# Splitting every fourth gate product of two ConvFFNs into an fp32r high and an fp16 low part

### What does this kernel compute?

```python
def conv_ffn(h, past_f, w_up, conv_w, w_down):
    z = h @ w_up
    g, up = jnp.split(z, 2, axis=-1)
    gc, new_past_f = causal_dwconv(g, past_f, conv_w)
    return (jax.nn.silu(gc) * up) @ w_down, new_past_f

def trunk(...):
    for l in range(DEPTH):                       # DEPTH = 2
        h = rmsnorm(x, norm_mix[l])
        ...                                      # l = 0: mixer_ab, l = 1: mixer_c
        x = x + y
        h = rmsnorm(x, norm_ffn[l])
        y, pf = conv_ffn(h, past_f[l], w_up[l], conv_f_w[l], w_down[l])
        x = x + y
    return rmsnorm(x, norm_final), ...
```

### Which lines change?

Gate products with j % 4 == 3 (j = 3, 7, 11, 15, 19: five in each FFN, ten of 44) are computed as split products, with `w_hi` from ScalarE and `w_lo` from VectorE. ScalarE reads their low half, VectorE merges the two halves into `g_sum` and scales from there. ScalarE makes the `w_hi` of a unit ahead of its silu instead of behind it (the second one of a unit with a split gate stays behind). The fp16 half copies of the hidden tiles move from VectorE to GpSimd, behind the low part. The rings of `w_hi` and `w_lo` have six places instead of five, with highs five ahead instead of four. `c_gate` and `c_val` lie in buffers that the first layer has left.

```diff
+def split_gate(key):
+    return key[0] == "g" and key[2] % 4 == 3
+
+SPLIT_PRODUCTS = [key for key in ORDER if key[0] in SPLIT_KINDS or split_gate(key)]
...
-SPLIT_DEPTH = 5
-HIGHS_AHEAD, LOWS_AHEAD = 4, 2
+SPLIT_DEPTH = 6
+HIGHS_AHEAD, LOWS_AHEAD = 5, 2
...
-_READS = np.cumsum([2 if key[0] == "g" else 1 for key in ORDER])
+_READS = np.cumsum([1 if key[0] != "g" else 3 if split_gate(key) else 2 for key in ORDER])
...
+        g_sum = sbuf("g_sum", T)
-        c_gate = sbuf("c_gate", DEPTH3 * T)[:].rearrange("p (i n) -> p i n", i=DEPTH3)
-        c_val = sbuf("c_val", DEPTH3 * T)[:].rearrange("p (i n) -> p i n", i=DEPTH3)
+        c_gate, c_val = conv0, conv1
...
# TensorE
                 for j in range(1, FF):
-                    product(("g", l, j), main(NORM_AT[norm]), T - NORM_AT[norm])
+                    if split_gate(("g", l, j)):
+                        split_product(("g", l, j), x_split, x16)
+                    else:
+                        product(("g", l, j), main(NORM_AT[norm]), T - NORM_AT[norm])
...
# ScalarE
                 for j in range(FF):
                     q = UNIT0[l] + j
+                    if split_gate(("g", l, j)):
+                        read_low("g", l, j, scale=1 / W_SCALE)
                     tap0(q, cst("conv_f_w", 3 * (FF * l + j)), begin("up", l, j))
                     read_low("up", l, j)
+                    if split_gate(("g", l, j)):
+                        split_highs("g", l, j)
+                    elif j:
+                        split_highs("up", l, j)
                     act.wait_ge(conv_done, q + 1)
...
                     if j:
                         hidden_high(l, j - 1)
-                    if j:
+                    if split_gate(("g", l, j)):
                         split_highs("up", l, j)
...
# GpSimd
+            def hidden_half(l, j):
+                own = slice(begin("down", l), T)
+                nc.gpsimd.tensor_scalar(hidden16[:, j, own], result[:, (FF * l + j) % DEPTH3, own], F16_MAX, -F16_MAX,
+                                        ALU.min, ALU.max).then_inc(hid16_ready, 1)
...
                     if j:
                         hidden_low(l, j - 1)
+                        hidden_half(l, j - 1)
                 hidden_low(l, FF - 1)
+                hidden_half(l, FF - 1)
...
# VectorE
-            def hidden_half(l, j):
-                dve.wait_ge(result_ready, UNIT0[l] + j + 1)
-                own = slice(begin("down", l), T)
-                half(hidden16[:, j, own], result[:, (FF * l + j) % DEPTH3, own]).then_inc(hid16_ready, 1)
...
                 for m in range(KD):
                     for s in splits(LOWS_AHEAD, "down", l, m):
                         split_low(s)
-                        if SPLIT_SLABS[s] == FIRST_TILE["down", l, 0] // 8 + LOWS_AHEAD:
-                            hidden_half(l, FF - 1)
...
-                    out = read("g", l, j)
                     o = begin("g", l, j)
+                    if split_gate(("g", l, j)):
+                        high, low = read_split("g", l, j)
+                        out = g_sum[:, 0:T - o]
+                        dve.scalar_tensor_tensor(out, high, 1 / W_SCALE, low, ALU.mult, ALU.add).then_inc(evacuated, 1)
+                        dve.wait_ge(evacuated, emptied("g", l, j) - 2)
+                    else:
+                        out = read("g", l, j)
...
                     gap3(q, cst("state_f", 2 * at, 2))
+                    if split_gate(("g", l, j)):
+                        split_lows("g", l, j)
                     if j:
                         split_lows("up", l, j)
                     taps_and_factor(q, lambda k: cst("conv_f_w", 3 * at + k), H_SCALE, "up", l, j)
-                    if j:
-                        hidden_half(l, j - 1)
```

More of the change, by code:

```diff
@@ L128 @@
 F16_MAX = 65504.0
-SPLIT_PRODUCTS = [key for key in ORDER if key[0] in SPLIT_KINDS]
+def split_gate(key):
+    return key[0] == "g" and key[2] % 4 == 3
+SPLIT_PRODUCTS = [key for key in ORDER if key[0] in SPLIT_KINDS or split_gate(key)]
 SPLIT_SLABS = sorted({t // 8 for key in SPLIT_PRODUCTS
@@ L1343, in ffn @@
                                       ALU.mult).then_inc(evacuated, 1)
+                    at = FF * l + j
                     dve.wait_ge(evacuated, emptied("g", l, j) - 1)
-                    at = FF * l + j
                     gap3(q, cst("state_f", 2 * at, 2))
+                    if split_gate(("g", l, j)):
+                        split_lows("g", l, j)
                     if j:
```

### Where does the old version spend its time?

One profiled execution on the slowest core, in us unless ns is written; L12 is line 12 of the kernel. 1 busy time (PEld: TensorE's weight loads), 2 busy tenths in 40 slices (PEclk: granted clock), 3 DMA queues, 4 the chain that ended last, 5 costly groups with the idle time before them and its releaser, 6 DMA issues.

```text
span 363.1 us, 8925 instructions; the slowest of 8 cores (358.4 to 363.1 us)
## 1 busy us (share of the span) xinstructions
PE 344.2 (95%) x3112; PEld 325.8 (90%) x3112; DVE 289.3 (80%) x757; ACT 211.3 (58%) x469; POOL 163.4 (45%) x353
## 2 busy tenths in 40 slices
PE   6999999989999999999999999999999999999960
PEld 5895599989999999999999999999999999989960
DVE  0469996749988988899958897668988898989940
ACT  2456744735666565698973551543666556697710
POOL 1189991447753342412234544464744444421110
PEclk9999999999999999999999999999999999999995
DMA  7999999999999999999999999899999999994005
GB/s 201 316 343 320 348 308 280 259 293 313 322 334 302 309 309 303 305 322 342 336 324 288 319 301 321 239 288 321 328 329 326 302 327 297 329 311 168 1 2 60
DMA packets 30814, 102.99 MB, mean 284 GB/s; under 512 B 4561, under 2 KB 6225, under 8 KB 30674
## 3 DMA queue, kind: packets, MB, share of 16 engines
q1 hardware_dynamic: 28608, 100.49, 87.6%
q10 hardware_dynamic: 2162, 1.94, 2.6%
HBM read 101.57 MB, written 0.84 MB: 282 GB/s over the span
## 4 chain that ended last, share of the span: by engine, by line
PE 84%; DMA 7%; issue 2%; POOL 2%; DVE 1%; SPq 1%; ACT 0%; POOLq 0%; DVEq 0%; ACTq 0%
PE psum L414 37%; PE psum L465 25%; PE psum L474 12%; DMA ring<-slabs 7%; PE psum L546 4%; PE psum L430 3%; PE psum L444 2%; POOL x_split L961 1%; POOL sumsq L969 1%; DVE w_lo L1219 1%; PE psum L495 1%; SPq L371 0%; PE psum L504 0%; DVE xg L1396 0%; DVE xg L1361 0%
## 5 line engine op out<-in xcount | busy, mean ns | idle before, releaser
L414 PE MATMUL psum<-xg,ring 128*128 128x138 f32 (+3 forms) x1024 | 135.5, 286 | 1.5 <-DMA ring<-slabs 0.9
L1219 DVE SCALAR_TENSOR_TENSOR w_lo<-ring,w_hi 128x1024 f16<-128x1024 f32 x104 | 129.3, 1262 | 0.0
L414 PEld LDWEIGHTS psum<-xg,ring 128*128 128x128 f32 x1024 | 126.2, 190 | 3.3 <-DMA ring<-slabs 1.5
L743 ACT ACTIVATE w_hi<-ring 128x1024 fp32r<-128x1024 f32 x104 | 107.5, 1050 | 4.3 <-DMA ring<-slabs 2.3
L465 PE MATMUL psum<-x_split,w_hi 128*128 128x272 f32 (+1 forms) x464 | 72.9, 299 | 0.0
L465 PEld LDWEIGHTS psum<-x_split,w_hi 128*128 128x128 f32 x464 | 61.5, 188 | 0.0
L979 POOL TENSOR_TENSOR result<-silu,factor 128x104 f32<-128x104 f32 (+1 forms) x44 | 19.2, 437 | 75.0 <-ACT silu L836 67.0
L465 PE MATMUL psum<-hidden,w_hi 128*128 128x272 f32 (+1 forms) x264 | 43.1, 301 | 0.0
L779 ACT ACTIVATE conv_out<-conv_in,const 128x136 f32<-128x136 f32 (+1 forms) x52 | 20.9, 402 | 32.5 <-DVE conv_in L1241 31.3
L836 ACT ACTIVATE silu<-conv_out 128x138 f32<-128x138 f32 (+1 forms) x44 | 14.0, 319 | 41.3 <-DVE conv_out L1254 41.3
L474 PE MATMUL psum<-x,w_lo 128*128 128x136 f16 (+1 forms) x464 | 37.8, 223 | 0.0
(11 more groups left out here) (129 smaller groups left out, 468.3 us busy)
## 6 DMA issues: line engine op xcount, KB each, us to landing
ring<-slabs SPq DMA_DIRECT2D x188, 512.0 KB, 7.6
mix_w<-mix ACTq DMA_DIRECT2D x1, 828.0 KB, 10.3
hv<-xv_in SPq DMA_DIRECT2D x1, 768.0 KB, 11.8
x_all<-x_in SPq DMA_DIRECT2D x4, 168.0 KB, 7.4
ln_v_rows<-lnv ACTq DMA_DIRECT2D x1, 384.0 KB, 8.1
const<-consts ACTq DMA_DIRECT2D x1, 258.0 KB, 6.8
y<-xg SPq DMA_DIRECT2D x1, 201.0 KB, 5.2
y<-xg ACTq DMA_DIRECT2D x1, 201.0 KB, 6.6
```

The source lines that it names most:

```text
L414: last = nc.tensor.matmul(psum[:, bank(*key), 0:n], tile(FIRST_TILE[key] + k), rhs(k), start=k == 0, stop=k == ks - 1)
L743: nc.scalar.activation(w_hi[:, s % SPLIT_DEPTH, :], slab(n), ACT.Copy, scale=W_SCALE).then_inc(w_hi_ready, 1)
L1219: dve.scalar_tensor_tensor(w_lo[:, i, :], slab(SPLIT_SLABS[s]), W_SCALE, w_hi[:, i, :].bitcast(F32), ALU.mult, ALU.subtract).then_inc(w_lo ...
```

### What were the times without the change?

| | before |
|---|---|
| median of 3 runs | 364.84 us (364.12 to 365.98) |
| the profiled execution | 365.04 us; span of the slowest core 363.1 us (cores 358.4 to 363.1) |
| TensorE matmul, weight load | 344.2 us (95%), 325.8 us (90%) |
| VectorE | 289.3 us (80%) |
| ScalarE | 211.3 us (58%) |
| GpSimd | 163.4 us (45%) |
| HBM read | 101.57 MB, 282 GB/s over the span |
| chain that ended last | TensorE 84%, DMA 7%, issue 2%, GpSimd 2%, VectorE 1% |

### What happened to the run time?

Slower: a run takes 3.4% more time than it did.

The kernel after the change takes 377.71 us (median of 5 runs) where the kernel before takes 364.84 us: slower, ratio 1.034 (95% interval 1.030 to 1.038). The profiled execution's span is 374.4 us on its slowest core, 363.1 us before. (On one later chip most executions, of the kernel before too, ran with one die at a lower granted clock, about 0.91; the last two experiments ran there, and their totals are to be read by ratio or not at all.)

What follows compares the result with a forecast made beforehand. TensorE was taken to pace the gate and up loops of both ConvFFNs; of 4.2 us saved by ten split gates about 3 would reach the end: 364.8 - 3 = 361.8 us, range 359.8 to 365.2.

Steps and rivals of the forecast that it cites:

- TensorE saves 0.42 us in each of ten split products, and all of it lies on the path: Gate and up loops of both ConvFFNs: ten split gate products save TensorE 4.2 us in all, all on the path.
- The price of 1.93 and 1.51 us: TensorE in the FFN loops: a plain gate product takes 1.93 us, an up or split product 1.51 us.
- VectorE: 13.3 us for four units, against 13.4 of TensorE: FFN loops: with half copies gone, one `w_lo` and a merge added, VectorE becomes as tight as TensorE.
- The starting point: VectorE in the FFN loops before the change: four units occupy it for 12.6 of 13.8 us.
- Moving the half copies frees VectorE of 0.9 us in four units: FFN loops: four half copies of 0.22 us each leave VectorE, 0.9 us in all.
- The half copy behind the low part may delay the last hidden tiles a little: GpSimd, end of each FFN: small delay; about 3 of the 4.2 us were therefore let reach the end.
- Loads will not starve TensorE: FFN loops: loads must rise from 304 to about 314 GB/s; the down stage drew 333, so no starvation.
- The strongest way to the other side: Split groups and down products: late `w_lo`, TensorE waits 0.4 us per split group, about 367 us; slower given 0.13.

Runs made afterwards that it cites:

- the last two experiments: Kernel after with half copies back on VectorE and split gates' `w_lo` cut short: 368.25 us profiled; kernel after with split gates and half-copy move taken back: ratio 1.0021.

### Why was the prediction wrong?

The forecast was 361.8 us, a gain of 3 us; the kernel became 12.9 us slower (364.84 to 377.71 us).

**The main cause.** The change makes VectorE the engine that paces the two ConvFFNs (before, it gained on TensorE, 2.93 against 3.45 us a unit, until it waited for the gate product from the eighth unit on; after, it never caught up) and then catches GpSimd's last product behind VectorE's `w_lo`. Down products need the last unit's hidden tile, and in every kernel but one the first FFN's down stage lasted 31.8 us plus the time from its start until GpSimd had written the last unit's result: 3.53 us before, 7.83 us after, hence 35.36 and 39.64 us. (The exception is the kernel with one wait added, 32.5 us, where the tile's low part was caught by the next `w_lo` instead. In the second FFN the same difference is 31.5 to 31.7 us, and 32.1 in that one kernel.) Of the first FFN's 4.3 us, 2.45 are VectorE's lag: it ended the last unit 4.10 instead of 1.65 us into the down stage. With the gates plain again and all else of the change kept, the lag was gone and the kernel took 368.47 us (1.0087 times before). The other 1.9 us come from the moved half copies; with only those put back the kernel took 371.44 us (1.0165 times before). With both put back it stood at 1.002 times before. So both parts are needed for the whole loss, and the split gates are the larger one: 8.8 us lie in the two down stages, 2.6 us in the loops.

Step by step:

- *TensorE saves 0.42 us in each of ten split products, and all of it lies on the path.* The path is wrong, and the size too. With the half copies back and seven eighths of nine split gates' `w_lo` left out, TensorE was busy throughout the second FFN's loop, which took 71.63 us, 1.44 below before: 0.29 us for each of its five split gates. A unit with a plain gate and one with a split gate in that loop (the gate products are those at 292.26 and 295.58, the others up products):

```profile
290.68 1.25 PE L472 MATMUL psum<-x_split,w_hi 128*128 128x268 f32 x8
...
292.26 2.04 PE L421 MATMUL psum<-xg,ring 128*128 128x134 f32 x16
294.05 1.24 PE L472 MATMUL psum<-x_split,w_hi 128*128 128x268 f32 x8
...
295.58 1.25 PE L472 MATMUL psum<-x_split,w_hi 128*128 128x268 f32 x8
...
297.13 1.24 PE L472 MATMUL psum<-x_split,w_hi 128*128 128x268 f32 x8
```

From up product to up product the plain unit takes 3.37 us, the split one 3.08. The first FFN's loop shows 0.29 us as well (3.44 and 3.15). The price of 1.93 and 1.51 us came from a row in which the two kinds take turns; two split products behind each other take 3.08 to 3.15 us, not 3.02. So 2.9 us were there to gain and not 4.2. And the second FFN's down stage then took 37.50 instead of 35.03 us, because VectorE finished the last unit no earlier. TensorE waited only 0.3 to 0.4 us in that down stage before and 2.3 us here: VectorE's and GpSimd's last unit was just behind it, and a faster TensorE only arrives there to wait.
- *VectorE: 13.3 us for four units, against 13.4 of TensorE.* This is the term that failed. It took 13.92 us, where TensorE, with the measured saving, wanted 13.5; so VectorE falls behind in each group of four instead of keeping up, and it ended the last unit 2.45 us later. The starting point was even too high: 12.6 us had been read from the mean wait for the gate product, where units without that wait took 2.93 us each, 11.7 for four. But the change was put at +0.7 us and came to +2.2. Four plain units without the half copy take 12.0 us, and the split gate adds 1.9 where 1.55 had been counted: 1.14 us for the second `w_lo`, 0.56 us of waiting until ScalarE has read the low half, 0.67 us for the merge and longer scalings, less 0.4 us because the tap, `factor` and the small operation ahead of `w_lo` are shorter in that unit. The longer scaling is not the price of reading `g_sum` from SBUF: in the first FFN it took 0.46 to 0.54 us when GpSimd's low part ran beside it and 0.27 when nothing of GpSimd's did, against 0.26 from PSUM. The larger part of the 1.5 us missed, some 1.1 us, is the next term.
- *Moving the half copies frees VectorE of 0.9 us in four units.* It freed nothing: in the first FFN's loop a plain unit takes 2.94 us in the mean with the half copy on VectorE (2.91 to 2.97) and 3.00 us without it (2.92 to 3.06). The half copy's 0.22 us overlapped its neighbours, so that it added only 0.14 us from start to start; with GpSimd's half copy beside it `factor` goes from 0.29 to 0.39 us, and the small operation ahead of `w_lo` from 0.27 to 0.38 in the mean. The second tap is no part of this: it takes 0.51 to 0.58 us instead of 0.35 beside GpSimd's low part in the kernel before as well.
- *The half copy behind the low part may delay the last hidden tiles a little.* Right in direction, far too small (1.9 us in each FFN), and for another reason. The old half copy made VectorE wait for GpSimd between two `w_lo`. Without it three `w_lo` run in a row, and GpSimd's three operations took 1.26, 1.18 and 1.23 us. One wait at the old place, and nothing else, brought the kernel from 1.034 to 1.0225 times before.
- *Loads will not starve TensorE.* Held: no matmul of the FFN loops waited for a load on any core, and the second loop drew 318 GB/s.
- *The strongest way to the other side, about 367 us: the longer VectorE chain leaves `w_lo` late, and TensorE waits 0.4 us in each split group and again at the down products.* It named the right chain, and the waits inside the loops had the size that it gave them: ten, 3.9 us in all. The down products it put far too low. By its own numbers (4.2 us saved, ten times 0.4 lost) it left some 2.4 us for them, and they lost 8.8.

What the change moved on ScalarE, `w_hi` ahead of silu, was no part of the loss: with the old order put back the two loops took 83.01 and 80.65 us instead of 77.19 and 74.79.

GpSimd's short copy of four columns shows best how the two engines hold each other up, in the kernel after, beside no `w_lo` and then beside one:

```profile
117.98 0.19 POOL L995 COPY new_f<-conv_in 128x4 f32<-128x4 f32 x1
...
123.08 1.21 DVE L1242 SCALAR_TENSOR_TENSOR w_lo<-ring,w_hi 128x1024 f16<-128x1024 f32 x1
123.08 1.25 POOL L995 COPY new_f<-conv_in 128x4 f32<-128x4 f32 x1
```

The Trainium skill, "SBUF — State Buffer", section "Who interferes with whom", says that a VectorE instruction with two SBUF inputs contends with a GpSimd instruction that reads SBUF, that the pair of ports they share is an exclusive lock, and that the order of issue decides which of the two blocks. `w_lo` reads two SBUF operands, and the trace agrees: 0.19 us becomes 1.25 us, the length of the `w_lo`. The Trainium skill, "Perfetto Trace Analysis", section "Optimizing Scalar/DVE Operations", warns that moving operations from VectorE to GpSimd might therefore not help; here it gave a plain unit nothing (2.94 us in the mean with the half copy on VectorE, 3.00 without).

What stays open: 1.5 of the 12.9 us, which lie in none of the four stages. That the longer tap, `factor` and scaling go with the GpSimd operation beside them is read from the timelines, where they are long when it is there and short when it is not; no run left GpSimd's half copy out without putting it elsewhere.

### What carries over to other kernels?

An engine with waits in its row is not free: before trading TensorE time for VectorE time, take what the first engine saves from a row in which the new products stand behind each other, count the second engine's period from units in which it waited for nothing, add the waits for reads that the new form needs, and give no credit for work moved to GpSimd where VectorE has two SBUF operands. Look at the hand-over between stages as well as at the loop: if the next stage needs the last unit of a slower engine, a gain of the faster engine in the loop is waited away there. And a wait that goes with a removed instruction may have been ordering other engines; here it kept a row of long VectorE instructions off GpSimd's last product.

### What did the runs show of the hardware?

- A GpSimd copy of four columns took 0.19 us by itself and 1.25 us when it started with a VectorE `scalar_tensor_tensor` of 1024 columns over two SBUF operands (1.21 us); three such GpSimd operations in a row each took the length of one of three VectorE instructions.
- The other way round, VectorE's tap of 138 columns took 0.51 to 0.58 us instead of 0.35 when GpSimd's low part ran at the same time, in the kernel before as in the one after, and `factor` 0.39 instead of 0.29 beside GpSimd's half copy. A scaling of 106 columns that reads two SBUF operands took 0.46 to 0.54 us beside GpSimd's low part, 0.27 with nothing of GpSimd's beside it.
- Two split products behind each other took TensorE 3.15 us (272 columns) or 3.08 us (268), a plain and a split one 3.44 or 3.37: the float32 product costs 0.29 us more, not the 0.42 that the chain of waits suggested.
- The stages repeat to about 0.1 us between cores and chips (the mixer took 56.63 or 56.64 us in all eight kernels), so a stage read from timelines resolves what the total, with its half per cent of spread, does not. The exceptions are single cores that took one stage 1.4 to 1.7 us longer. One of them, in the second down stage of the kernel after, had a granted clock of 0.50, the lower of TensorE's two levels (1.2 and 2.4 GHz), for some 3 us; TensorE had waited 1.74 us for a `w_lo` and worked for 1 us since. Six of the eight cores kept 1.00 there.
